# A hybrid decoder layer: attention turned to stationary probabilities, with selection planes from a DRAM scratch

## The chip, the cores and the metric

The kernel runs on all 8 cores of one Trainium2 chip. Each core takes one of the eight sequences of the batch, and no core talks to another. The metric is the device time of the slowest core, in microseconds (us).

## The reference, cut to what matters

One decoder layer on 2,048 positions of width 1,024: a SwiGLU block, a layer norm, two token mixers side by side (attention and a gated short convolution) with gates and an output projection, a layer norm, a second SwiGLU block, a layer norm. The change touches the attention alone. It has 8 heads of width 128 and cuts the keys into 8 blocks of 256. A query sees its own block causally and, of the earlier blocks, the three whose mean key has the largest product with it:

```
k_mean = mean(kb, axis=3)
gate = where(past, q . k_mean, -inf)
_, sel = top_k(gate, 3)
...
p = softmax(concat([s_sel, s_own]))
out = p_sel @ v_sel + p_own @ v_own
```

## The kernel before, in words

The sequence is worked off in four tiles of T = 512 positions (t = 0 to 3), and each tile goes through the whole layer: ffn(1), a layer norm, mixer(t), a layer norm, ffn(2), a layer norm and the store. All activations lie transposed, features on the partitions. Weights come as panels through a ring of six slots, loaded by POOL's DMA queue in the order of their use; a slot is loaded again when the matmuls on it are done. SP's queue loads the f32 input of a tile (xf) and stores the output (outT, eight stores of 256 KB a tile).

Each engine works off one list in order. The class Prog notes which tile an operation reads and writes and puts the semaphore waits in. So the order in which the Python code emits operations is the order of each engine's queue, and an operation that waits holds all behind it on its engine.

In mixer(t) (L510) the projections K, Q and V come first. KT holds the keys of all positions so far, VV the values, hT the queries of the tile (hT[:, h]) and later the results (hT[:, 8 + h] of the attention, hT[:, 16 + c] of the convolution). In tiles 2 and 3 (need_sel) a selection follows: 32 small matmuls give each query's products with the block means (L583), VectorE adds a mask for blocks that aren't past (L587), finds the top 8 of 8 for each head and 128 queries with 32 MAX8 (L590), and compares with the third (L591); selb holds 1 or 0 with queries on the partitions.

The attention takes the keys in chunks kc of 128. emit_S (L662) computes the scores transposed, keys on the partitions and 512 queries along the free axis; ScalarE writes their exp as bf16 to PT (L670); VectorE multiplies with a triangle where chunk and queries lie on the diagonal (L674) and, in tiles 2 and 3, with the plane of the block (L677, L680). A plane is a head's 0 or 1 for one block and 512 queries, the same on all 128 partitions. make_plane (L639) builds it with four matmuls, whose weights are a column of selb repeated 128 times and whose moving operand is the identity, and VectorE copies it from PSUM (L650). emit_PV (L686) has V as weights and PT moving (512 columns), and once more with a matrix of ones as weights (L695), which gives the row sums on all partitions. After a head's last chunk ScalarE computes the reciprocal of the sums by Ln and Exp (L700, L701) and VectorE multiplies (L702). PV runs two chunks behind the scores (LOOK = 2). Scores, outputs and sums have two PSUM banks each; in tiles 2 and 3 one bank is for planes and one for the convolution.

Between the chunks the loop calls conv_gen, which has five pieces for each of 8 channel groups: three matmul groups of eight (with VectorE's copy and product behind two of them), and VectorE's taps. There are 40 pieces; one is called every max(1, jobs // 40) steps, and what is left is called after the loop. Then come the gates and the two output projections (GA and PP), on hT.

Of the kernel before, what the change touches and what calls it, by code (L numbers as in the profile page):

```python
# [9 lines left out]
F32 = mybir.dt.float32  # L10
# [19 lines left out]
NSLOT = int(os.environ.get("K_NSLOT", "6"))  # L30
SLOTF = 3072
NSCR = 8
# [5 lines left out]
class Prog:  # L38
# [60 lines left out]
    def dma(self, queue, semkey, fn, reads=(), writes=()):  # L99
# [7 lines left out]
        for t in writes:  # L107
            self.lastw[t] = (semkey, v)
            self.readers[t] = {}

# [160 lines left out]
def build_nc(ntiles=NT, stop=None):  # L271
# [5 lines left out]
    outT = nc.dram_tensor("outT", [D, S], F32, kind="ExternalOutput").ap()  # L277
    xTv = xT.rearrange("(c p) s -> p c s", p=128)
    oTv = outT.rearrange("(c p) s -> p c s", p=128)

    with ExitStack() as es:
        def sb(name, shape, dt):
# [4 lines left out]
                   ["slot%d" % i for i in range(NSLOT)] + ["st%d" % c for c in range(8)]  # L287
# [4 lines left out]
        VV = sb("VV", [128, S // 128, D], BF16)  # L292
# [9 lines left out]
        onesb = sb("onesb", [128, 128], BF16)  # L302
# [9 lines left out]
        PT = [sb("PT%d" % i, [128, T], BF16) for i in range(4)]  # L312
        planes = sb("planes", [128, 7, T], BF16)
        Gm = sb("Gm", [128, 256], F32)
        top8 = sb("top8", [128, 32, 8], F32)
# [3 lines left out]
        pbk = [es.enter_context(nc.psum_tensor("pb%d" % i, [128, T], F32)) for i in range(8)]  # L319
# [4 lines left out]
        ps_S = RR([0, 1])  # L324
        ps_O = RR([2, 3])
        ps_D = RR([4, 5])
        ps_P = RR([6, 7])
        scr_rr = RR(range(NSCR))
        pt_rr = RR(range(4))
# [17 lines left out]
        P.op("pool", lambda e: e.memset(onesb[:], 1.0), writes=["onesb"])  # L347
# [34 lines left out]
        def mm_group(bank, W, col0, ncol_stride, rhs_chunks, nk, wtok, rtoks, m=128):  # L382
            def fn(e):
                ins = None
                for k in range(nk):
                    ins = e.matmul(pbk[bank][:, :], lhsT=W[:, k * ncol_stride + col0:k * ncol_stride + col0 + m],  # L386
                                   rhs=rhs_chunks(k), start=(k == 0), stop=(k == nk - 1))
# [3 lines left out]
        def wide_mm(specs, rhs_k, rtok_k, nk=8):  # L391
            for k in range(nk):
                def fn(e, k=k):
                    ins = None
                    for (bank, W, wt, col0, stride) in specs:
                        ins = e.matmul(pbk[bank][:, :], lhsT=W[:, k * stride + col0:k * stride + col0 + 128],  # L396
# [15 lines left out]
        def layer_norm(li, want_bf16, after_chunk=None):  # L412
# [3 lines left out]
            P.op("pe", lambda e: e.matmul(pbk[b1][:, :], lhsT=onesf[:], rhs=acc1[:], start=True, stop=True),  # L416
                 reads=["onesf", "acc1"], writes=[PS(b1)])
            P.op("pe", lambda e: e.matmul(pbk[b2][:, :], lhsT=onesf[:], rhs=acc2[:], start=True, stop=True),
# [4 lines left out]
            P.op("dve", lambda e: e.tensor_scalar(out=mean[:], in0=pbk[b1][:, :], scalar1=1.0 / D, scalar2=None, op0=ALU.mult),  # L423
                 reads=[PS(b1)], writes=["acc1"])
            P.op("dve", lambda e: e.tensor_tensor(out=scr[si][:], in0=mean[:], in1=mean[:], op=ALU.mult), reads=["acc1"], writes=[SC(si)])
            P.op("dve", lambda e: e.scalar_tensor_tensor(out=var[:], in0=pbk[b2][:, :], scalar=1.0 / D, in1=scr[si][:],
# [407 lines left out]
```

How the kernel before makes its waits and increments, by code:

```python
        def run(engobj, name):  # L118
            for need, fn, inc in P.streams[name]:
                for k, v in need:
                    engobj.wait_ge(P.semh[k], v)
                if fn is None:
                    continue
                ins = fn(engobj)
                ins.then_inc(P.semh[inc[0]], inc[1])
```

## Time and profile before

| what | value |
|---|---|
| median of 3 runs | 2070.59 us (2070.36 to 2071.28) |
| the profiled execution, its span on the slowest core | 2070.3 us |
| spans of all cores | 2067.2 to 2070.3 us |
| TensorE matmul busy | 1807.1 us (87%) |
| VectorE, ScalarE busy | 889.3 us (43%), 609.8 us (29%) |
| mean granted clock of TensorE | 0.956 of full speed |

The profiled execution gives its span, from the first instruction to the last, which is within 0.3 us of the median. In the profile PE is TensorE's matmuls, PEld its weight loads, DVE VectorE, ACT ScalarE, POOL GpSimd and SP the sync engine. L386 is line 386 of the kernel above, where the projections' matmul groups are all recorded. "x8" is a count. A matmul's booked time includes the pipeline behind its last column, so the times of matmuls that follow each other overlap.

### The profile page before, as it was taken

To read this page: it belongs to the slowest core of one execution; us is meant where nothing else is said; L and a number is where in the kernel's file an instruction comes from. 1 tells how busy PE (TensorE), PEld (TensorE's weight loads), DVE (VectorE), ACT (ScalarE), POOL (GpSimd) and SP (SyncE) were. 2 spreads that over 40 slices of the span, in tenths; PEclk is the share of its full clock that TensorE was granted. 3 is DMA by queue.
4 is the path that set the end of the run, shared out by engine and by line. 5 is a ranking of instruction groups with operands and counts; after the bars stand their busy time and mean duration, and the time that the engine had idled before them with its cause. 6 is when DMAs were issued, how large, how long until landed. Compare 5 with 4: busy or idle time off the path is not lost.

```text
span 2070.3 us, 26556 instructions; the slowest of 8 cores (2067.2 to 2070.3 us)
## 1 busy us (share of the span) xinstructions
PE 1807.1 (87%) x8589; PEld 837.5 (40%) x8752; DVE 889.3 (43%) x1578; ACT 609.8 (29%) x1008; POOL 234.4 (11%) x478
## 2 busy tenths in 40 slices
PE   5979897998989997998987888989899868889796
PEld 2435443443435443443434343434344433434342
DVE  0144636234244526234154675441513457754415
ACT  1114323213132433313132344241311424442412
POOL 1101110111101110111101000101111100001110
PEclk9999998999999998999998999989999989999898
DMA  9977785999959466899969223949999552138593
GB/s 177 160 130 112 120 128 89 151 167 181 180 95 163 83 104 100 136 168 178 181 110 147 48 37 59 148 78 169 164 194 170 85 94 37 22 60 145 81 170 83
DMA packets 70949, 253.83 MB, mean 123 GB/s; under 512 B 7200, under 2 KB 11296, under 8 KB 70816
## 3 DMA queue, kind: packets, MB, share of 16 engines
q0 software_dynamic: 61760, 234.91, 70.2%
q1 hardware_dynamic: 9056, 17.22, 3.1%
q8 instruction: 75, 1.23, 0.2%
q14 instruction: 58, 0.48, 0.1%
HBM read 478.59 MB, written 8.39 MB: 235 GB/s over the span
## 4 chain that ended last, share of the span: by engine, by line
PE 77%; DVE 11%; issue 5%; ACT 4%; DMA 1%; DVEq 0%; ACTq 0%; POOL 0%; POOLq 0%
PE pb L386 63%; PE pb L396 5%; PE pb L561 3%; PE pb L693 2%; PE pb L695 2%; PE pb L667 2%; DVE planes L650 1%; ACT PT L670 1%; DVE acc L409 1%; DVE scr L440 1%; PE pb L645 1%; DVE PT L680 1%; DMA ring<-wpk 1%; DVE xf L758 1%; PE pb L416 1%
## 5 line engine op out<-in xcount | busy, mean ns | idle before, releaser
L386 PE MATMUL pb<-xb,ring 128*128 128x512 bf16 x4142 | 946.1, 384 | 49.6 <-DMA ring<-wpk 24.7
L386 PEld LDWEIGHTS pb<-xb,ring 128*128 128x128 bf16 x4224 | 414.8, 99 | 554.1 <-issue 77.8
L386 PE MATMUL pb<-hT,ring 128*128 128x512 bf16 x2131 | 474.3, 379 | 18.1 <-DVE hT L497 8.4
L365 POOL DMA_DIRECT2D ring<-wpk x400 | 212.6, 532 | 1448.2 <-PE pb L386 1097.4
L386 PEld LDWEIGHTS pb<-hT,ring 128*128 128x128 bf16 x2176 | 212.1, 98 | 275.2 <-issue 21.3
L497 DVE TENSOR_TENSOR hT<-scr,pb 128x512 bf16<-128x512 f32 x176 | 119.3, 687 | 474.9 <-PE pb L386 425.1
L670 ACT ACTIVATE PT<-pb 128x512 bf16<-128x512 f32 (+1 forms) x320 | 167.5, 532 | 272.0 <-PE pb L667 180.7
L495 ACT ACTIVATE scr<-pb 128x512 f32<-128x512 f32 x176 | 102.9, 598 | 415.7 <-PE pb L386 407.1
L396 PE MATMUL pb<-xb,ring 128*128 128x512 bf16 x376 | 103.1, 440 | 63.3 <-ACT xb L445 62.5
L408 ACT ACTIVATE scr<-xf 128x512 f32<-128x512 f32 x84 | 53.1, 632 | 271.1 <-DVE xf L505 231.0
L505 DVE SCALAR_TENSOR_TENSOR xf<-pb,xf 128x512 f32<-128x512 f32 x64 | 44.3, 692 | 189.5 <-PE pb L386 187.0
L693 PE MATMUL pb<-PT,VV 128*128 128x512 bf16 (+3 forms) x311 | 107.7, 346 | 15.9 <-DVE PT L674 6.2
L667 PE MATMUL pb<-hT,KT 128*128 128x512 bf16 (+3 forms) x306 | 106.3, 348 | 6.2 <-ACT PT L670 5.1
L695 PE MATMUL pb<-PT,onesb 128*128 128x512 bf16 (+3 forms) x315 | 109.4, 348 | 1.1 <-ACT PT L670 0.6
L396 PEld LDWEIGHTS pb<-xb,ring 128*128 128x128 bf16 x384 | 41.7, 110 | 130.2 <-issue 98.1
L645 PE MATMUL pb<-identb,selb 128*128 128x128 bf16 x384 | 39.7, 230 | 59.0 <-DVE planes L650 34.1
L680 DVE TENSOR_TENSOR PT<-PT,planes 128x512 bf16<-128x512 bf16 x160 | 66.3, 422 | 32.5 <-ACT PT L670 32.0
L445 ACT ACTIVATE xf<-xf,vecs 128x512 f32<-128x512 f32 x96 | 71.6, 806 | 20.1 <-DVE xf L453 20.0
L650 DVE CAST planes<-pb 128x512 bf16<-128x512 f32 x96 | 66.4, 692 | 19.7 <-PE pb L645 10.2
L744 DVE TENSOR_TENSOR scr<-scr,pb 128x512 f32<-128x512 f32 x32 | 22.0, 688 | 116.7 <-PE pb L386 116.7
L453 DVE TENSOR_TENSOR xf<-scr,nmr 128x512 f32<-128x512 f32 x96 | 65.0, 688 | 0.0
L440 DVE TENSOR_TENSOR scr<-xf,rstd 128x512 f32<-128x512 f32 x96 | 65.0, 687 | 0.0
(66 smaller groups left out, 997.2 us busy)
## 6 DMA issues: line engine op xcount, KB each, us to landing
ring<-wpk POOLq DMA_DIRECT2D x304, 512.0 KB, 9.9
ring<-wpk POOLq DMA_DIRECT2D x64, 704.0 KB, 14.3
ring<-wpk POOLq DMA_DIRECT2D x32, 768.0 KB, 17.5
xf<-xT SPq DMA_DIRECT2D x4, 2048.0 KB, 32.9
outT<-xf SPq DMA_DIRECT2D x32, 256.0 KB, 11.6
xb<-xT POOLq DMA_DIRECT2D x4, 1024.0 KB, 17.9
cstf<-cst SPq DMA_DIRECT2D x1, 384.0 KB, 4.7
vecs<-vec SPq DMA_DIRECT2D x1, 48.0 KB, 1.8
```

Of the source, the lines that this page charges most:

```text
L365: return e.dma_start(out=ring[slot][:, 0:F], in_=src)
L386: ins = e.matmul(pbk[bank][:, :], lhsT=W[:, k * ncol_stride + col0:k * ncol_stride + col0 + m], rhs=rhs_chunks(k), start=(k == 0), stop=(k ...
L396: ins = e.matmul(pbk[bank][:, :], lhsT=W[:, k * stride + col0:k * stride + col0 + 128], rhs=rhs_k(k), start=(k == 0), stop=(k == nk - 1))
L440: P.op("dve", lambda e, c=c, s1=s1: e.tensor_tensor(out=scr[s1][:], in0=xf[:, c, :], in1=rstd[:], op=ALU.mult), reads=[("xf", c), "rstd"], ...
L495: P.op("act", lambda e, bg=bg, si=si: e.activation(out=scr[si][:], in_=pbk[bg][:, :], func=AF.Silu), reads=[PS(bg)], writes=[SC(si)])
L497: P.op("dve", lambda e, bu=bu, si=si, j=j: e.tensor_tensor(out=hT[:, j, :], in0=scr[si][:], in1=pbk[bu][:, :], op=ALU.mult), reads=[SC(si) ...
L650: P.op("dve", lambda e, n=n, bp=bp: e.tensor_copy(out=planes[:, n, :], in_=pbk[bp][:, :]), reads=[PS(bp)], writes=[("pl", n)])
L667: P.op("pe", lambda e: e.matmul(pbk[bs][:, q0:T], lhsT=KT[:, h, kc * 128:(kc + 1) * 128], rhs=hT[:, h, q0:T], start=True, stop=True), read ...
L670: P.op("act", lambda e: e.activation(out=PT[pi][:, q0:T], in_=pbk[bs][:, q0:T], func=AF.Exp, scale=SCALE), reads=[PS(bs)], writes=[("PT", ...
L680: P.op("dve", lambda e: e.tensor_tensor(out=PT[pi][:, :], in0=PT[pi][:, :], in1=planes[:, n, :], op=ALU.mult), reads=[("PT", pi), ("pl", n ...
L693: e.matmul(pbk[bo][:, q0:T], lhsT=VV[:, kc, h * 128:(h + 1) * 128], rhs=PT[pi][:, q0:T], start=first, stop=last, skip_group_check=True)
L695: return e.matmul(pbk[bd][:, q0:T], lhsT=onesb[:], rhs=PT[pi][:, q0:T], start=first, stop=last, skip_group_check=True)
```

## The change

PV is turned: 128 queries of PT are the weights, and V of one head with a column of ones behind it (129 columns, of 130 that are kept) moves, so that the output has queries on the partitions and the sum of the row in column 128. The output of all heads goes to the same two banks (O4, banks 4 and 5). After a head, VectorE takes the reciprocal and multiplies into obuf (finish), four transposes turn it back (flip), and ScalarE copies it to hT.

Two chunks, one block n of 256 keys, are taken together: up to 1,024 columns of scores in a pair of PSUM banks, one exp, one product with the triangle for both, and one with the plane, which is read twice. The order of the blocks is the own two first, then the past ones. PV runs three blocks behind the scores.

The planes are no longer built by matmuls. selb is transposed by four matmuls, copied by ScalarE, and stored to a DRAM scratch (64 rows of 512 bf16); SP's queue loads a row for each head and block to all 128 partitions, into eight slots, each reloaded after its use. The gate's Gm and top8 lie in PT[0]'s place. The convolution has banks 6 and 7 in all tiles, which flip uses too, and its pieces are spread over the loop's steps by their share. NSCR, the count of f32 scratches, goes from 8 to 7.

The core of the diff (the rest changes only how PSUM banks are named):

```diff
-NSCR = 8
+NSCR = 7
+NPT = 4
+NPL = 8
+VW = 130
...
+    seld = [nc.dram_tensor("seld%d" % i, [NH * 8, T], BF16, kind="Internal").ap() for i in range(2)]
...
-        VV = sb("VV", [128, S // 128, D], BF16)
+        VV = sb("VV", [128, S // 128, NH, VW], BF16)
...
-        P.op("pool", lambda e: e.memset(onesb[:], 1.0), writes=["onesb"])
+        P.op("pool", lambda e: e.memset(VV[:, :, :, HD:VW], 1.0), writes=["vones"])
...
+                sb_ = 6
+                spv = pbk[sb_].bitcast(BF16)
+                def tfn(e):
+                    ins = None
+                    for sub in range(4):
+                        ins = e.transpose(out=spv[0:64, sub * 128:(sub + 1) * 128],
+                                          in_=selb[:, sub * 8:(sub + 1) * 8, :].rearrange("p a b -> p (a b)"), identity=identb[:])
+                    return ins
+                P.op("pe", tfn, reads=["selb", "identb"], writes=[PS(sb_)])
+                P.op("act", lambda e: e.copy(out=selT[0:64].rearrange("p a b -> p (a b)"), in_=spv[0:64, 0:T]),
+                     reads=[PS(sb_)], writes=[("ob", 1)])
+                P.dma("sp", "seldl", lambda e: e.dma_start(out=seld[t - 2], in_=selT[0:64].rearrange("p a b -> p (a b)")),
+                      reads=[("ob", 1)], writes=["seld"])
...
-            def make_plane(h, n):
...
+            uses = [(h, n) for h in range(NH) for n in [2 * t] + list(range(2 * t))] if need_sel else []
+            pslot = {u: i % NPL for i, u in enumerate(uses)}
+            pstate = {"next": 0}
+            def load_plane():
+                if pstate["next"] < len(uses):
+                    h, n = u = uses[pstate["next"]]
+                    pstate["next"] += 1
+                    i = pslot[u]
+                    P.dma("sp", "pl%d" % i, lambda e: e.dma_start(out=planes[:, i, :], in_=seld[t - 2][h * 8 + n].partition_broadcast(128)),
+                          reads=["seld"], writes=[("pl", i)])
+            for _ in range(NPL):
+                load_plane()
...
+            def regions(n):
+                if n == 2 * t + 1:
+                    return [(2 * n, 0, 256), (2 * n + 1, 256, 384)], 384
+                if n == 2 * t:
+                    return [(2 * n, 0, 0), (2 * n + 1, T, 128)], T + 384
+                return [(2 * n, 0, 0), (2 * n + 1, T, 0)], 2 * T
+            def emit_S(h, n):
...
+                    for kc, c0, q0 in regs:
+                        ins = e.matmul(pp[g][:, c0:c0 + T - q0], lhsT=KT[:, h, kc * 128:(kc + 1) * 128], rhs=hT[:, h, q0:T],
+                                       start=True, stop=True)
...
+                P.op("act", lambda e: e.activation(out=PT[pi][:, 0:width], in_=pp[g][:, 0:width], func=AF.Exp, scale=SCALE),
+                     reads=banks, writes=[("PT", pi)])
...
+                        w = two
+                        pl = planes[:, i, :].rearrange("p (o b) -> p o b", o=1).to_broadcast([128, 2, T])
+                    P.op("dve", lambda e: e.tensor_tensor(out=w, in0=w, in1=pl, op=ALU.mult),
+                         reads=[("PT", pi), ("pl", i)], writes=[("PT", pi)])
+                    load_plane()
...
+            O4 = pp[2][:, :].rearrange("p (s c) -> p s c", c=256)
+            def emit_PV(h, n, pi):
...
+                    for kc, col, sub, first in mms:
+                        ins = e.matmul(O4[:, sub, 0:HD + 1], lhsT=PT[pi][:, col:col + 128], rhs=VV[:, kc, h, 0:HD + 1],
+                                       start=first, stop=True, skip_group_check=True)
...
+            def finish(h):
+                i = ob_rr.next()
+                P.op("dve", lambda e: e.reciprocal(out=rec[i][:], in_=O4[:, :, HD:HD + 1]), reads=[PS(4), PS(5)], writes=[("rec", i)])
+                P.op("dve", lambda e: e.tensor_tensor(out=obuf[i][:], in0=O4[:, :, 0:HD], in1=rec[i][:].to_broadcast([128, 4, HD]), op=ALU.mult),
+                     reads=[PS(4), PS(5), ("rec", i)], writes=[("ob", i)])
+                return i
+            def flip(h, i):
+                b = conv_banks.next()
+                v = pbk[b].bitcast(BF16)
...
+                        ins = e.transpose(out=v[:, sub * 128:(sub + 1) * 128], in_=obuf[i][:, sub, :], identity=identb[:])
...
+                P.op("act", lambda e: e.copy(out=hT[:, 8 + h, :], in_=v[:, 0:T]), reads=[PS(b)], writes=[HT(8 + h)])
...
-            jobs = [(h, kc) for h in range(NH) for kc in range(nkc)]
-            every = max(1, len(jobs) // NPIECE)
-            LOOK = 2
+            order = [2 * t + 1, 2 * t] + list(range(2 * t))
+            jobs = [(h, n) for h in range(NH) for n in order]
+            LOOK = 3
...
+                    emit_PV(h, n, made[step - LOOK])
+                    if n == order[-1]:
+                        todo.append((step + 2, h, finish(h)))
+                while done * len(jobs) < (step + 1) * NPIECE:
                     next(conv_it, None)
+                    done += 1
+                if todo and todo[0][0] <= step:
+                    flip(*todo.pop(0)[1:])
```

## Rows read from the trace of the kernel before

**Rows 1.** The page's head: span, and busy time of each engine.
```profile
span 2070.3 us, 26556 instructions; the slowest of 8 cores (2067.2 to 2070.3 us)
...
PE 1807.1 (87%) x8589; PEld 837.5 (40%) x8752; DVE 889.3 (43%) x1578; ACT 609.8 (29%) x1008; POOL 234.4 (11%) x478
```

**Rows 2.** Stretches table, the attention stages of tiles 0 to 3; columns first.
```profile
core 0: us, PE busy (x) PEld busy (x) DVE busy (x) ACT busy (x) POOL busy (x), PEclk, DMA share, GB/s
199.00:266.80 67.80, 60.31 (x293) 27.73 (x297) 42.26 (x89) 22.90 (x49) 8.77 (x25) 0.97 0.69 115
649.50:734.60 85.10, 78.56 (x381) 35.47 (x388) 43.23 (x88) 39.63 (x78) 8.83 (x25) 1.00 0.57 98
1120.50:1274.50 154.00, 118.56 (x671) 56.10 (x682) 104.56 (x243) 60.71 (x113) 9.38 (x25) 0.93 0.31 54
1661.00:1844.20 183.20, 141.98 (x817) 66.30 (x834) 126.80 (x289) 77.54 (x142) 9.00 (x25) 0.94 0.26 44
```

**Rows 3.** The chain that ended last: start, us, what.
```profile
49.11 10.74 PE pb L386 x49
```

**Rows 4.** Timeline of tile 3's start: start, us, engine, line, operation.
```profile
1661.04 0.94 PE L583 MATMUL pb<-kmT,hT 128*128 128x8 bf16 x32 [1.05 <-DVE VV L572]
...
1662.62 8.64 DVE L590 MAX8 top<-Gm 128x8 f32<-128x8 f32 x32
...
1672.05 0.59 PE L645 MATMUL pb<-identb,selb 128*128 128x128 bf16 x4 [10.06 <-DVE selb L591]
1672.74 0.69 DVE L650 CAST planes<-pb 128x512 bf16<-128x512 f32 x1 [0.95 <-PE pb L645]
...
1682.02 3.62 PE L386 MATMUL pb<-xb,ring 128*128 128x512 bf16 x8 [0.22 <-issue]
```

**Rows 5.** Stretches table, tile 3's start; columns as in rows 2.
```profile
1672.00:1682.00 10.00, 4.08 (x28) 2.63 (x30) 4.25 (x7) 0.00 (x0) 0.00 (x0) 0.50 0.73 134
1682.00:1686.00 4.00, 3.98 (x11) 1.46 (x11) 1.28 (x3) 0.60 (x1) 0.00 (x0) 0.51 0.01 4
1686.00:1700.00 14.00, 12.03 (x71) 5.45 (x69) 9.82 (x20) 6.58 (x12) 1.17 (x3) 1.00 0.17 26
```

**Rows 6.** Waits in tile 3's loop, 1681.5 to 1844.2: total us, times, longest.
```profile
PEld pb L693 <- issue: 19.6, 35, 1.5
...
PE pb L645 <- DVE planes L650: 14.2, 20, 1.7
```

**Rows 7.** Timeline of TensorE inside tile 3's loop.
```profile
1740.14 0.38 PE L645 MATMUL pb<-identb,selb 128*128 128x128 bf16 x4 [0.32 <-DVE planes L650]
```

**Rows 8.** Groups by shape, tile 3: busy us, mean ns, idle before and releaser.
```profile
L670 ACT ACTIVATE PT<-pb 128x512 bf16<-128x512 f32 x104 | 61.0, 596 | 88.6 <-PE pb L667 53.4 <-PE pb L645 23.4 <-PE pb L695 3.6
...
L693 PE MATMUL pb<-PT,VV 128*128 128x512 bf16 x102 | 38.6, 378 | 7.0 <-DVE PT L680 5.5 <-DVE PT L674 1.0
...
L693 PEld LDWEIGHTS pb<-PT,VV 128*128 128x128 bf16 x128 | 12.4, 97 | 24.4 <-issue 19.6
...
L670 ACT ACTIVATE PT<-pb 128x128 bf16<-128x128 f32 x8 | 2.2, 278 | 5.4 <-PE pb L667 4.5 <-DVE PT L674 0.4
...
L667 PE MATMUL pb<-hT,KT 128*128 128x128 bf16 x8 | 1.8, 219 | 0.2
```

**Rows 9.** Groups by line, VectorE, tile 3: busy us, mean ns, idle before.
```profile
L680 DVE TENSOR_TENSOR PT<-PT,planes 128x512 bf16<-128x512 bf16 x96 | 39.4, 422 | 18.8 <-ACT PT L670 18.4
L650 DVE CAST planes<-pb 128x512 bf16<-128x512 f32 x56 | 38.8, 692 | 11.4 <-PE pb L645 6.0 <-DVE PT L680 0.5
L674 DVE TENSOR_TENSOR PT<-PT,trib 128x128 bf16<-128x128 bf16 x32 | 6.8, 220 | 1.8 <-ACT PT L670 1.4
...
L702 DVE TENSOR_TENSOR hT<-pb,scr 128x512 bf16<-128x512 f32 x7 | 4.8, 692 | 1.2 <-ACT scr L701 0.9
```

**Rows 10.** Instructions on the output tensor: issue ns, min, median, max; landings.
```profile
L806 SPq DMA_DIRECT2D outT<-xf x32: 332/332/354, 479.9 to 2067.8; - x32
...
DMA to landing us min/median/max: 2.0/11.6/15.1
```

**Rows 11.** The page's DMA parts: queues, and issues by size.
```profile
q1 hardware_dynamic: 9056, 17.22, 3.1%
...
xf<-xT SPq DMA_DIRECT2D x4, 2048.0 KB, 32.9
```

**Rows 12.** Stretches table of the convolution's tiles alone, tile 3: VectorE busy.
```profile
1661.00:1844.20 183.20, 32.84 (x48) 0.94 0.26 44
```

**Rows 13.** Timeline of TensorE at the end of tile 0's attention stage.
```profile
254.17 1.89 PE L386 MATMUL pb<-xb,ring 128*128 128x512 bf16 x8
...
259.06 7.03 PE L386 MATMUL pb<-xb,ring 128*128 128x512 bf16 x24 [3.00 <-DVE hT L635]
```

More of the change, by code:

```diff
@@ L1 @@
-import os
 from contextlib import ExitStack
@@ L109, in dma, with join @@
             self.readers[t] = {}
+    def join(self, dst, srcs):
+        r = self.readers.setdefault(dst, {})
+        for s in srcs:
+            found = dict(self.readers.get(s, {}))
+            if self.lastw.get(s) is not None:
+                k, v = self.lastw[s]
+                found[k] = max(v, found.get(k, 0))
+            for k, v in found.items():
+                r[k] = max(v, r.get(k, 0))
     def final_wait(self, eng, semkeys):
@@ L311, in build_nc @@
         uhalo = sb("uhalo", [128, 8, 2], F32)
[L312 to L315, printed above, removed]
+        PT = [sb("PT%d" % i, [128, 2 * T], BF16) for i in range(NPT)]
+        gbuf = PT[0].ap().bitcast(F32)
+        Gm = gbuf[:, 0:256]
+        top8 = gbuf[:, 256:512].rearrange("p (a b) -> p a b", b=8)
+        planes = sb("planes", [128, NPL, T], BF16)
+        obuf = [sb("obuf%d" % i, [128, 4, 128], BF16) for i in range(2)]
+        rec = [sb("rec%d" % i, [128, 4, 1], F32) for i in range(2)]
+        selT = obuf[1]
         selb = sb("selb", [128, 32, 8], BF16)
@@ L513, in mixer @@
             specs = []
-            NWK = int(os.environ.get("K_NWK", "3"))
+            NWK = 3
             if NWK:
@@ new lines, in mixer, with fn @@
+            O4 = pp[2][:, :].rearrange("p (s c) -> p s c", c=256)
+            opened = {}
+            def emit_PV(h, n, pi):
+                regs, _ = regions(n)
+                mms = []
+                for kc, c0, q0 in regs:
+                    for sub in range(q0 // 128, 4):
+                        first = (h, sub // 2) not in opened
+                        opened[(h, sub // 2)] = True
+                        mms.append((kc, c0 + sub * 128 - q0, sub, first))
+                def fn(e):
+                    ins = None
+                    for kc, col, sub, first in mms:
+                        ins = e.matmul(O4[:, sub, 0:HD + 1], lhsT=PT[pi][:, col:col + 128], rhs=VV[:, kc, h, 0:HD + 1],
+                                       start=first, stop=True, skip_group_check=True)
+                    return ins
+                P.op("pe", fn, reads=[("VV", n // 2, h // 2, n % 2), ("PT", pi), "vones"], writes=[PS(4), PS(5)])
```

167 lines of the change are left out of this document (64 added, 103 removed).

## The prediction

> **What bounds the kernel now.** I read the page's head first: the span is 2070.3 us and TensorE is the busiest engine [rows 1]. The span and the median of the runs, 2070.6 us, differ by 0.3 us, which I add at the end. The change touches only the four attention stages, so I cut them out: from the last V projection to the first matmul of the gates they last 67.8, 85.1, 154.0 and 183.2 us, 490.1 in all [rows 2]. In tile 3 TensorE is booked 142.0 of 183.2 us, VectorE 126.8, ScalarE 77.5, and the DMA share is 0.26. Booked matmul time counts a pipeline's tail, so I count columns instead: 49 matmuls of 512 columns take 10.74 us in the chain [rows 3], 0.216 us each, 0.42 ns a column.
>
> In tile 3 the code issues per head 7,424 columns of scores and 14,848 of PV (V and ones), and in all 192 convolution matmuls and 56 planes of 512 columns: 25.0 + 50.1 + 41.4 + 12.1 = 128.6 us. The rest is waiting, of two kinds. At the start TensorE stands 10.06 us for the top-8 chain (32 MAX8, 8.64 us); then seven planes go out one by one, so that the first convolution group starts at 1682.02, 21 us into the stage, and takes 3.62 us for 8 matmuls [rows 4]. The granted clock there is half (0.50 and 0.51 in these stretches) [rows 5]. Within the loop TensorE waits 14.2 us for plane copies, and V's weight loads stand 19.6 us behind issue [rows 6].
>
> **PV with the probabilities as weights.** A full 128x512 block cost two matmuls of 512 columns (0.43 us). It becomes four pairs of a load and 129 columns. Priced: four plane matmuls of 128 columns, each with its own load, take 0.38 us [rows 7], of which the last one's own 219 ns [rows 8] is pipeline, so 0.055 us a pair. One weight load alone is booked at 97 ns [rows 8], which bounds a pair from above if the load cannot run under the matmul before; from below, 129 columns at 0.42 ns are 0.054. I take 0.055, since that row has the same shape. Pairs per head are 16t+10 in tile t: 10, 26, 42, 58.
>
> The Trainium skill, "TensorE: Matmul & The Clock Gate", section "Back-to-back issue gap", gives some 81 ns per matmul of 128 columns in a real stream of loads and matmuls. By that the 1,088 pairs would cost 28 us more and the total would be about 1972; the row says 55 ns, for weights that stood ready long before.
>
> **Planes.** 96 groups of four matmuls and 96 copies of 692 ns on VectorE [rows 9] go, 66 us of VectorE. For them come per tile four transposes, one ScalarE copy, one 64 KB store, and 40 and 56 loads of 128 KB. SP issues each in about 0.33 us [rows 10]; its queue has nothing else between the tile's xf load and its stores, and eight planes are in hand, more than one head ahead. A load waits for the mask that frees its slot, and behind it stand only later planes. Landing: 256 KB stores took 2.0 us at best, 11.6 median [rows 10]; 2 MB of xf took 32.9 us, 2.1 us per 128 KB [rows 11]; the hardware queue's 17.22 MB took 3.1% of 16 engines, 0.5 us per 128 KB. The masks need one per 2 us, so I cost the supply in the loop at nothing.
>
> **Masks and exp.** Masks cost 422 ns for 512 columns, 220 for 128 [rows 9]: 0.153 us plus 0.526 ns a column, so 0.69 for 1,024, 0.42 for the own block and 0.29 for each of two triangles. If the repeated plane operand loses the bf16 rate, the f32 row (692 for 512) gives 1.23. I take the former; both operands are still dense bf16. Exp: 596 and 278 ns [rows 8] give 0.83 ns a column, 1.02 us for 1,024, 0.91 for 896, 0.49 for 384. Ln and the second exp go; a copy of 512 (about 0.6 us) comes.
>
> **Sum per head.** TensorE, tiles 0 to 3: scores 0.54, 1.40, 2.27, 3.13; PV 0.55, 1.43, 2.31, 3.19; three convolution groups 5.18; the turn back (four transposes) 0.22. Totals 6.5, 8.2, 10.0, 11.7 us. VectorE: convolution 32.84/8 = 4.1 [rows 12], triangles 0.58, finish 0.9 (an f32 multiply of 512 at 0.69 and a reciprocal of four elements, about 0.2), in tiles 2 and 3 masks of 3.2 and 4.6: 5.6, 5.6, 8.8, 10.2. ScalarE at most 8.1. So TensorE leads, with VectorE close.
>
> **The new wait.** There is now one set of sums for all heads, in banks 4 and 5. The next head's first PV waits until VectorE has finished the last head, and ahead of that on VectorE's queue stands the mask of the score block just issued. In tile 3 no convolution piece falls on that step: from the end of the group before, scores 0.43 with a tail of 0.16 (378 ns booked for 216 [rows 8]), exp 1.02, mask 0.69, finish 0.9, and three hand-offs between engines of 0.1 (from a plane's matmuls to its copy, 1672.64 to 1672.74 [rows 4]) make 3.5 us, under which TensorE has 1.3 us of work (two scores, one PV). The stall is 2.2 us, seven times. In tile 2 a convolution group falls in and 0.5 is left; in tile 1, with no mask, 0.8. In tile 0, three groups on two banks wait for VectorE's last convolution step, about 1.1 per head. Loops: 60.7, 71.4, 83.3, 109.2 us. The last blocks' drain has no convolution left to cover it: 2 us per tile.
>
> **The start.** The 11.2 us to the selection stay. Then 0.6 transposes, 1.7 for a first group at half clock (3.62 against 1.89 [rows 4, 13]), and the planes: copy, store, load. TensorE has four blocks of scores, the first PV and three groups to do, some 8.8 us. Store and load take 4.0 us by the best landing and 23 by the median; the DMA share is still 0.73 in that stretch [rows 5]. I take 2 us of wait, range 0 to 14. Start: 15.5 us.
>
> Stages after: 62.7, 73.4, 100.8 and 126.7, together 363.6, which is 126.5 less. 2070.3 - 126.5 + 0.3 = **1944 us**. Costed at nothing: one scratch fewer, because seven cover FFN pieces that come every 3.5 us (16 matmuls) and are free again after an activation and a product; the ones column's fill on POOL, once.
>
> **Rivals.**
> - *Weights don't run ahead.* Every pair at a load's own 97 ns: 1,088 x 0.042 = 46 us, 1990. Against it: the back-to-back row [rows 7]. For it: these weights are fresh from VectorE. 0.09.
> - *Masks at the f32 rate.* VectorE rises to 11.4 and 13.9 us per head, about a head's whole time: 27 us more, 1971. 0.06.
> - *Waiting remains as it was.* The loops run at 78% of TensorE's dense time as tile 3's does now (25.0 + 50.1 + 41.4 and the 49 planes left, 10.6, in the 162.2 us from 1682.02 on), because the finish chain outgrows its estimate. A stall over 3 us would cost the clock as well: after 3.00 us of idling in tile 0 a run of 24 matmuls took 7.03 us, 1.7 more than 24 x 0.216 and a tail, where eight just before took 1.89 [rows 13]. Loops 373 in place of 325: with the drains in that figure about 1984. 0.11.
> - *Planes set the pace: slower.* Each load reads one kilobyte row 128 times, which no row shows. If 128 KB take P us one after another, tiles 2 and 3 take 96P in place of 192.5; the gain is gone at P = 3.3. At the stores' median landing, 5.8 us per 128 KB, it is 557 us, in all 2309. That would also be the case where the load is not spread over the engines. For it: 11.6 us per store; against: 2.0 at best, and a share of 0.17 in the loop [rows 5]. 0.08.
>
> The Trainium skill, "DMA: Bandwidth & Descriptors", section "Anatomy of one DMA", puts a DMA at 2.0 us plus its bytes at 436 GB/s. Served one at a time the planes would take 2.3 us each by it, 221 us in all, an estimate of 1973. The best store [rows 10] agrees with the size of that; several in flight would hide it.
>
> **The numbers.** Forecast 0.64, on its own 1912 to 1968: dense TensorE work alone (291 plus 27 us of starts) is the floor, 1898. The rest is 0.02 for no net change. The range takes in bounds and rivals up to 1992, from 1908. Faster by over 0.2% (about what a measurement of this kernel can tell): 0.64 + 0.09 + 0.06 + 0.11 = 0.90; same 0.02; slower 0.08.
>
> **What would show it.** Right: PV pairs 55 ns apart; 1,024-column masks at 0.69 and exps at 1.02 us; no wait for planes after a tile's first; one TensorE gap of about 2 us per head in tile 3; stages near 63, 73, 101 and 127 us. Wrong: pairs at 80 to 98 ns, masks at 1.2, SP's loads landing over 2 us apart, or half clock inside the loop.

## The result and the profile after

The changed kernel takes 2022.7 us in the median against 2070.65 for the kernel before; the ratio is 0.9746, 95% interval 0.9731 to 0.9762. Some executions of a kernel have the cores of a die at a lower granted clock and take some 2 to 15% longer; they are in the medians but in no ratio, and of runs 8 and 9 below only one and two are without it, so that these have no interval. It is faster, as forecast, but 1944 us and the range to 1992 were wrong. The profiled execution took 2016.57 us. The page's head, which answers to [rows 1]:

```profile
span 2015.0 us, 26090 instructions; the slowest of 8 cores (2002.0 to 2015.0 us)
...
PE 1750.3 (87%) x8952; PEld 835.8 (41%) x8952; DVE 809.9 (40%) x1354; ACT 561.1 (28%) x818; POOL 230.4 (11%) x478
```

The four attention stages, here cut from the first score product (tiles 2 and 3: from the gate's products) to the last turn back, in the stretches table that answers to [rows 2] (PEclk is the granted clock: 1.00 is full, 0.50 is half clock):

```profile
core 7: us, PE busy (x) PEld busy (x) DVE busy (x) ACT busy (x) POOL busy (x), PEclk, DMA share, GB/s
197.99:282.96 84.97, 62.00 (x339) 30.40 (x337) 43.03 (x81) 14.12 (x23) 7.77 (x25) 0.87 0.56 97
669.03:745.53 76.50, 68.56 (x499) 37.97 (x497) 43.31 (x81) 30.19 (x39) 7.76 (x25) 1.00 0.63 107
1129.95:1250.53 120.58, 89.48 (x695) 50.96 (x693) 72.18 (x155) 46.44 (x56) 9.61 (x25) 0.93 0.63 113
1636.32:1788.98 152.66, 114.30 (x853) 63.83 (x854) 80.89 (x170) 60.95 (x72) 7.73 (x25) 0.89 0.50 101
```

Forecast were 62.7, 73.4, 100.8 and 126.7 us: the stages are 434.7 instead of 363.6. All else is 2015.0 - 434.7 = 1580.3 us, as before (2070.3 - 490.1 = 1580.2). So the whole miss of this execution, 71.1 us, lies in the stages: 22.3, 3.1, 19.8 and 26.0. Tile 0's stage is even 17 us longer than before the change. In tiles 0, 2 and 3 TensorE waits, and its granted clock is 0.87 to 0.93.

The durations of the new operations are as forecast. Tile 3's loop, by shape, answers to [rows 8, 9]:

```profile
L697 ACT ACTIVATE PT<-pp 128x1024 bf16<-128x1024 f32 x42 | 41.5, 1030 | 45.7 <-PE pp L692 45.5 <-DVE cvs L655 0.2
L732 PE MATMUL pp<-VV,PT 128*128 128x129 bf16 x392 | 31.7, 221 | 17.9 <-DVE obuf L740 15.4 <-DVE PT L712 2.6
...
L712 DVE TENSOR_TENSOR PT<-PT,planes 128x1024 bf16<-128x1024 bf16 x41 | 27.5, 686 | 35.1 <-ACT PT L697 35.1
```

The waits tell where a good part of the 71 us is. TensorE's longest in tiles 0, 2 and 3 (us in total, times, longest):

```profile
PE pp L401 <- DVE hT L659: 18.3, 7, 3.3
...
PE pp L615 <- DVE selb L606: 10.0, 1, 10.0
PE pp L401 <- DVE hT L659: 9.3, 6, 1.6
PE pp L732 <- DVE PT L712: 6.9, 5, 2.2
PE pp L732 <- DVE obuf L740: 3.3, 7, 0.5
...
PE pp L732 <- DVE obuf L740: 15.4, 7, 2.3
PE pp L615 <- DVE selb L606: 10.4, 1, 10.4
PE pp L732 <- DVE PT L712: 5.3, 9, 2.1
PE pp L401 <- DVE hT L659: 3.5, 6, 0.6
```

L401 is a convolution group that waits for L659, the last product of the channel before; L732 is PV, waiting for the finish (L740) or a mask (L712). The finish waits are the forecast ones (7 x 2.2 in tile 3, 7 x 0.5 in tile 2). Of the 31.1 us on L659 it had 8.8, all in tile 0. And a wait can cost more than its length. TensorE's timeline around one of tile 3's:

```profile
1702.52 1.89 PE L401 MATMUL pp<-xb,ring 128*128 128x512 bf16 x8
1704.24 0.59 PE L692 MATMUL pp<-hT,KT 128*128 128x512 bf16 x2
1704.67 0.62 PE L732 MATMUL pp<-VV,PT 128*128 128x129 bf16 x8
1705.13 0.59 PE L692 MATMUL pp<-hT,KT 128*128 128x512 bf16 x2
1707.91 0.33 PE L732 MATMUL pp<-VV,PT 128*128 128x129 bf16 x3 [2.19 <-DVE obuf L740]
1708.08 2.96 PE L401 MATMUL pp<-xb,ring 128*128 128x512 bf16 x8
1710.84 1.06 PE L692 MATMUL pp<-hT,KT 128*128 128x512 bf16 x2
```

After 2.19 us of idling the same eight matmuls take 2.96 us instead of 1.89, and the two scores after them 1.06 instead of 0.59: about 1.5 us more behind this wait. It isn't so each time. Behind five of tile 3's seven finish waits, of 2.19 us each, the group of eight is slow (2.96 to 3.45 us). Behind the other two it isn't, and one of them is the longest of all:

```profile
1691.97 0.33 PE L732 MATMUL pp<-VV,PT 128*128 128x129 bf16 x3 [2.25 <-DVE obuf L740]
1692.14 1.89 PE L401 MATMUL pp<-xb,ring 128*128 128x512 bf16 x8
```

So the length of the wait alone doesn't decide; what else does is not shown here. The line with eight PV pairs, 0.62 us, gives a pair as (0.62 - 0.221)/7 = 0.057 us.

### The profile page after: what moved, and what is told of

Its sections match the earlier page's. It is cut to its first block, busy times and chain, and to the rows that moved or that the text cites. A ratio compares the mean times of both kernels' runs of the same rounds, so it can differ in the third digit from the quotient of the medians.

```text
span 2015.0 us, 26090 instructions; the slowest of 8 cores (2002.0 to 2015.0 us)
## 1 busy us (share of the span) xinstructions
PE 1750.3 (87%) x8952; PEld 835.8 (41%) x8952; DVE 809.9 (40%) x1354; ACT 561.1 (28%) x818; POOL 230.4 (11%) x478
## 4 chain that ended last, share of the span: by engine, by line
PE 78%; DVE 10%; issue 4%; ACT 4%; DMA 2%; DVEq 0%; ACTq 0%; POOL 0%; SPq 0%; POOLq 0%
PE pp L401 65%; PE pp L411 5%; PE pp L576 3%; PE pp L732 2%; PE pp L692 2%; ACT PT L697 2%; DVE acc L424 1%; DVE scr L455 1%; DMA ring<-wpk 1%; DVE xf L818 1%; DVE obuf L740 1%; ACT L444 1%; PE pp L431 1%; DVE hT L659 1%; DMA planes<-seld 1%
## 5 line engine op out<-in xcount | busy, mean ns | idle before, releaser
L401 PE MATMUL pp<-xb,ring 128*128 128x512 bf16 x4224 | 962.3, 388 | 67.8 <-DVE hT L659 31.1
L401 PEld LDWEIGHTS pp<-xb,ring 128*128 128x128 bf16 x4224 | 416.0, 99 | 576.5 <-issue 113.9
L401 PE MATMUL pp<-hT,ring 128*128 128x512 bf16 x2176 | 476.8, 379 | 15.8 <-DVE hT L512 8.4
L401 PEld LDWEIGHTS pp<-hT,ring 128*128 128x128 bf16 x2176 | 212.0, 98 | 275.4 <-issue 21.4
L512 DVE TENSOR_TENSOR hT<-scr,pp 128x512 bf16<-128x512 f32 x176 | 119.1, 687 | 471.7 <-PE pp L401 427.5
L510 ACT ACTIVATE scr<-pp 128x512 f32<-128x512 f32 x176 | 102.8, 598 | 414.1 <-PE pp L401 414.0
L697 ACT ACTIVATE PT<-pp 128x1024 bf16<-128x1024 f32 (+2 forms) x160 | 138.6, 900 | 177.9 <-PE pp L692 172.2
L411 PE MATMUL pp<-xb,ring 128*128 128x512 bf16 x384 | 102.3, 435 | 62.4 <-ACT xb L460 62.4
L732 PE MATMUL pp<-VV,PT 128*128 128x129 bf16 x1088 | 89.4, 224 | 37.1 <-DVE obuf L740 24.9
L732 PEld LDWEIGHTS pp<-VV,PT 128*128 128x128 bf16 x1088 | 73.2, 100 | 74.0 <-issue 53.3
L411 PEld LDWEIGHTS pp<-xb,ring 128*128 128x128 bf16 x384 | 41.3, 109 | 129.1 <-issue 96.2
L692 PE MATMUL pp<-hT,KT 128*128 128x512 bf16 (+1 forms) x320 | 87.6, 358 | 2.8 <-ACT PT L697 2.8
L712 DVE TENSOR_TENSOR PT<-PT,planes 128x1024 bf16<-128x1024 bf16 (+1 forms) x96 | 61.0, 643 | 61.3 <-ACT PT L697 45.0
## 6 DMA issues: line engine op xcount, KB each, us to landing
xf<-xT SPq DMA_DIRECT2D x4, 2048.0 KB, 30.8
```

The source lines that it names most:

```text
L401: ins = e.matmul(pbk[bank], lhsT=W[:, k * ncol_stride + col0:k * ncol_stride + col0 + m], rhs=rhs_chunks(k), start=(k == 0), stop=(k == nk ...
L411: ins = e.matmul(pbk[bank], lhsT=W[:, k * stride + col0:k * stride + col0 + 128], rhs=rhs_k(k), start=(k == 0), stop=(k == nk - 1))
L510: P.op("act", lambda e, bg=bg, si=si: e.activation(out=scr[si][:], in_=pbk[bg], func=AF.Silu), reads=[PS(bg)], writes=[SC(si)])
L512: P.op("dve", lambda e, bu=bu, si=si, j=j: e.tensor_tensor(out=hT[:, j, :], in0=scr[si][:], in1=pbk[bu], op=ALU.mult), reads=[SC(si), PS(b ...
L692: ins = e.matmul(pp[g][:, c0:c0 + T - q0], lhsT=KT[:, h, kc * 128:(kc + 1) * 128], rhs=hT[:, h, q0:T], start=True, stop=True)
L697: P.op("act", lambda e: e.activation(out=PT[pi][:, 0:width], in_=pp[g][:, 0:width], func=AF.Exp, scale=SCALE), reads=banks, writes=[("PT", ...
```

## Experiments

Times are of the profiled executions, stages those of the slowest core, cut as above (the first expectations cut slightly otherwise: 84.6, 120.5 and 154.0 us for the changed kernel's tiles 0, 2 and 3). Each later kernel stands on the ones named.

| kernel | us | ratio to before, interval | stages of tiles 0 to 3 |
|---|---|---|---|
| changed | 2016.57 | 0.9746 (0.9731, 0.9762) | 85.0, 76.5, 120.6, 152.7 |
| 1 flip without a turn | 1998.23 | 0.9644 (0.9627, 0.9661) | 71.0, 76.8, 110.9, 152.1 |
| 2 mask behind finish | 2002.57 | 0.9724 (0.9667, 0.9781) | 84.9, 76.5, 121.0, 134.5 |
| 3 = 1 and 2 | 1974.64 | 0.9612 (0.9546, 0.9678) | 71.1, 76.8, 107.0, 132.5 |
| 4 constant planes | 2014.07 | 0.9725 (0.9710, 0.9741) | 82.3, 76.3, 118.4, 149.8 |
| 5 = 3, early selection | 1973.17 | 0.9522 (0.9507, 0.9538) | 71.1, 76.8, 117.3, 141.8 |
| 6 = 3, tile 0 | 1955.59 | 0.9449 (0.9432, 0.9465) | 56.6, 70.5, 110.8, 129.1 |
| 7 = 5 and 6, front channel | 1958.43 | 0.9444 (0.9424, 0.9464) | 56.6, 70.5, 130.1, 141.1 |
| 8 = 6, refill held | 1986.35 | none | 56.6, 70.5, 128.8, 140.5 |
| 9 = 5, 6, refill held | 1961.67 | none | 56.6, 70.5, 128.4, 140.6 |
| 10 = 9, let go in steps | 1942.86 | 0.9379 (0.9364, 0.9394) | 56.6, 70.5, 114.7, 133.6 |
| 11 = 6, let go in steps | 1972.26 | 0.9500 (0.9481, 0.9518) | 56.6, 70.5, 115.5, 133.9 |
| 12 = 6, two banks | 1963.05 | 0.9488 (0.9468, 0.9509) | 62.7, 70.5, 113.1, 129.2 |

In 5, 7, 9 and 10 the stages of tiles 2 and 3 begin with three V panels (10.6 us) that stand ahead of the stage in the others. The executions behind the ratios of 2 and 3 spread, over 22 and 25 us, so for these two the reading goes by the stages of the one that was profiled. In runs 1 to 4 the stages gain 4 to 5 us more than the kernel; in part that is half clock behind the cut (in run 3 the 10 us behind tile 2's stage ran at 0.79, in the changed kernel at 1.00). A stage that an edit doesn't touch moves by up to 2.7 us between runs (tile 0 in run 4, tile 2 in run 12).

**1. The flip without a turn.**

```diff
-                b = conv_banks.next()
+                b = conv_banks.items[conv_banks.i % 2]
```

> The flip uses the convolution bank that is next in turn but takes no turn, so that a channel's first group no longer lands on the bank that the channel's last product frees. Theory (the flip's extra turn is what makes TensorE wait for the last product of the convolution): the waits of L401 on L659, 31.1 us in all, fall under 3 us; tile 0's attention stage goes from 84.6 to 64 to 69 us (its 18.3 us of waits and what the half clock adds behind them), tile 2's from 120.5 to 107 to 112, tile 3's from 154.0 to 149 to 152, the kernel by 30 to 40 us, to about 0.981 to 0.985 of the changed kernel's time (1976 to 1987 us). Rival (the wait only moves: VectorE is late with everything, and the same groups wait for the first product or the copy instead): waits of the same sum at other lines, stages within 3 us, kernel within 5 us.

Measured: the kernel gains 18.3 us, tile 0's stage 14.0, tile 2's 9.7. Waits of L401 on L659 are gone in tiles 2 and 3; in tile 0 they go from 18.3 to 11.4 only:

```profile
PE pp L401 <- DVE hT L659: 11.4, 7, 2.0
PE pp L732 <- DVE obuf L740: 4.1, 1, 4.1
```

The theory holds for tile 2 and for the part of tile 0 that goes. With the flip's turn a channel takes four turns on two banks, so its first group meets the bank of the last product; with three, its second group does, a group later. That rest is the wait that the prediction had priced, at 1.1 us a head, here 1.6. The 4.1 us are the drain, untouched. My 30 to 40 us were too much, and tile 0's stage missed its 64 to 69.

**2. The mask behind the finish.** The products with triangle and plane move from emit_S to mask_S:

```diff
+                if step < len(jobs):
+                    mask_S(*jobs[step], made[step])
                 while done * len(jobs) < (step + 1) * NPIECE:
```

> The mask of the newest block is queued on VectorE behind the finish of the head before, not ahead of it. Theory (in tiles 2 and 3 the first PV of a head waits for a finish that stands behind a mask of 0.69 us, and the wait of up to 2.3 us also costs the clock): the wait of L732 on the finish goes from 15.4 us in tile 3 to 6 to 9 us, the granted clock of the stage rises from 0.89 to 0.92 or more, tile 3's stage falls from 154.0 to 141 to 147 us, tile 2's by 1 to 4, the kernel by 8 to 16 us. Rival A (the clock is low in tile 3 for another reason, the convolution or the start): the wait falls by as much, the clock stays at 0.89 and the stage falls by 6 to 8 us only. Rival B (the finish waits for its own PV and not for the mask): wait, stage and kernel stay within 2 us.

Tile 3's row in the stretches table, and the same place as in the timeline above:

```profile
1639.95:1774.43 134.48, 104.65 (x853) 60.47 (x854) 81.48 (x170) 60.89 (x72) 7.73 (x25) 0.95 0.57 115
```
```profile
1705.41 0.33 PE L734 MATMUL pp<-VV,PT 128*128 128x129 bf16 x3 [0.80 <-DVE obuf L742]
1705.58 1.89 PE L401 MATMUL pp<-xb,ring 128*128 128x512 bf16 x8
```

The finish wait goes from 15.4 to 5.7 us, 9.7 less, and the stage falls by 18.2. The same 853 records of matmuls are booked 104.65 us instead of 114.30: about half of the gain is the clock, 0.95 in place of 0.89. Behind a wait of 0.80 us the group takes 1.89 again. The theory holds in tile 3 and the gain is larger than it said; in tile 2 the finish wait goes too (3.3 us), but the waits on L659 grow from 9.3 to 11.3 and the stage gains nothing.

**3. Both.**

> Both edits, the flip without a turn and the mask behind the finish. Theory (two separate waits): the gains add, 40 to 55 us, kernel at about 1962 to 1977 us; tile 3's stage 136 to 144 us with a clock of 0.93 or more. Rival (they are one and the same wait of TensorE, taken by whichever of the two is later): the sum is that of the better one alone, about 35 us, 1980 us or more.

41.9 us, more than 18.3 + 14.0 (by stages 47.3 against 23.8 + 17.8). They are two waits; in tile 2 one had covered the other, since edit 2 alone left its stage at 121.0, and on top of edit 1 it brings 110.9 to 107.0. Tile 3's stage is even below the 136 to 144 expected, at a clock of 0.92 where 0.93 or more was.

**4. Constant planes.** All plane loads read one block, seldc, in place of seld[t - 2].

> The planes are read from a constant block of ones in DRAM that is written once at the kernel's start; this tile's selection is still computed, turned and stored, but the planes don't wait for the store to land (left out: the selection has no effect on the result, all earlier blocks count). Theory (in tiles 2 and 3 the head of the stage waits for the trip of the selection through DRAM, a store that lands in 7.2 and 5.2 us): the wait of PV on the first masks (6.9 and 5.3 us) falls to under 2 us each, tile 2's stage goes from 120.5 to 112 to 116, tile 3's from 154.0 to 147 to 150, the kernel by 9 to 14 us. Rival (the planes themselves are late, since the weight panels fill the DMA engines, and the store's landing is hidden behind them): waits fall by under 2 us, kernel within 4 us.

The rival holds: the waits on masks fall by 1.2 and 1.4 us and the kernel by 2.5, less than the 7 us over which the changed kernel's own executions spread. The DMA issues from 1129.6 to 1170 us, first here (KB each, median us to landing):

```profile
ring<-wpk POOLq DMA_DIRECT2D x3, 768.0 KB, 12.0
planes<-seldc SPq DMA_DIRECT2D x16, 128.0 KB, 9.9
seld<-obuf SPq DMA_DIRECT2D x1, 64.0 KB, 8.1
```

and in the changed kernel:

```profile
ring<-wpk POOLq DMA_DIRECT2D x3, 768.0 KB, 13.7
planes<-seld SPq DMA_DIRECT2D x15, 128.0 KB, 7.2
seld<-obuf SPq DMA_DIRECT2D x1, 64.0 KB, 7.2
```

Asked for 7 us earlier, the planes land no sooner in tile 2: VectorE's first wait for one is 6.7 us instead of 5.2. At that time the ring fetches panels of 768 KB. In tile 3 they come somewhat sooner, and the first wait is 2.4 us instead of 5.5.

**5. Selection early.** Gate and MAX8 chain are queued behind the first V panel, and V is evicted by ScalarE in tiles 2 and 3:

```diff
+                if need_sel and i == 1:
+                    choose()
                 W, wt = take_panel("VP", i)
...
-                    eng = "act" if sp == 0 else "dve"
+                    eng = "act" if sp == 0 or need_sel else "dve"
```

> On top of both edits (flip without a turn, mask behind the finish): in tiles 2 and 3 the gate products and the chain of MAX8 are queued behind the first V panel instead of behind all four, and V is evicted by ScalarE there; only the turn of the selection, its copy and its store stay ahead of the attention. Theory (the 10.0 and 10.4 us for which TensorE waits for the selection are idle time that three V panels of some 3.4 us each can cover, and the half clock behind them goes too): the wait for the selection falls under 1 us in both tiles, the stretch from the gate or the first S product to the last flip falls by 10 to 13 us in each, the kernel from 1974.6 to 1948 to 1956 us. Rival (the first planes are late by what the weight panels put on the DMA engines, so TensorE now waits for them instead): the wait on the first masks grows from 6.5 to 10 us or more in each tile, and the kernel gains under 12 us.

The rival holds. The 10 us of selection wait are gone in both tiles, and PV's waits on masks rise to 17.4 and 18.7 us. The timeline of tile 2's start, the lines of the store, the planes and their first user:

```profile
1120.00 0.50 SPq L627 DMA_DIRECT2D seld<-obuf  x1
...
1127.70 17.27 SPq L677 DMA_DIRECT2D planes<-seld  x10
...
1140.67 0.42 DVE L721 TENSOR_TENSOR PT<-PT,planes 128x512 bf16<-128x512 bf16 x1 [16.93 <-DMA planes<-seld]
```

The store is through 7.7 us after its issue, the first plane 13 us after that. That the idle 10 us had been the time in which the ring caught up is an inference here; runs 8 and 9 test it.

**6 and 12. Tile 0.**

```diff
-            conv_banks = RR([6, 7])
+            conv_banks = RR([6, 7, 1] if t == 0 else [6, 7])
-            LOOK = 3
+            LOOK = 2 if t == 0 else 3
-                while done * len(jobs) < (step + 1) * NPIECE:
+                while done * (len(jobs) + LOOK) < (step + 1) * NPIECE:
```

> On top of both edits: in tile 0 the convolution takes three banks instead of two (the bank that the one-bank last block leaves free), the PV products follow the S products by two jobs instead of three, and the convolution's pieces are spread over the closing steps too (that last one in all tiles). Theory (what is left in tile 0 is the wait of a channel's second group on the last product of the channel before, 11.4 us, and the drain of two heads behind the last convolution piece, 7 us): tile 0's stage falls from 71.1 to 57 to 62 us, the other stages by 0 to 1.5 each, the kernel from 1974.6 to 1961 to 1967 us. Rival (VectorE sets tile 0's pace, with 42.7 us of work in 71.1 and its dependent steps in a row): the wait moves to the finish or the flip, the stage stays over 67 us.

Better than expected. Tile 0's and tile 1's rows:

```profile
196.02:252.59 56.57, 52.67 (x332) 27.90 (x335) 40.97 (x79) 14.55 (x23) 8.90 (x25) 1.00 0.81 136
639.11:709.65 70.54, 66.78 (x490) 38.42 (x497) 43.81 (x81) 30.26 (x39) 8.68 (x25) 1.00 0.64 110
```

Full clock in tile 0, and in tile 1 the spreading brings 6.3 us that I had not expected: its seven finish waits fall from 5.9 to 0.2 us. Run 12 takes the third bank back (first line of the diff):

> The run with tile 0's edits, but with two banks for the convolution in tile 0 again, so that only the shorter lookahead and the spreading over the closing steps are left of them. Theory (two separate losses in tile 0, the wait for the bank and the drain): the bank wait of some 1.6 us a head comes back and the drain stays away, tile 0's stage 64 to 67 us, between 56.6 with both and 71.0 with neither, tile 1's stays at 70.5; kernel 8 to 10 us above 1955.6. Rival (the third bank does nothing and the order of the pieces did it all): tile 0's stage within 1.5 us of 56.6. Other rival (the third bank did it all, and the drain is hidden by nothing): stage 69 us or more.

62.7 us, 1.3 below the theory's range, and the kernel 7.5 above run 6: shorter lookahead and spreading bring 8.4 of the 14.5, the bank 6.1. Two edits with a gain each, then, but not two losses cleanly apart: in run 12 the finish wait of the drain, 4.1 us, is gone, and the waits of L401 on VectorE have also shrunk, from 11.4 us to 5.2, with two banks as before. The 8.4 us are about half drain and half bank wait.

**7. All of it, with a channel of the convolution first.** 5 and 6 together, and five next(conv_it) ahead of the loop in tiles 2 and 3.

> Both of these on top of both edits, and in tiles 2 and 3 one whole channel of the convolution ahead of the first S product, to cover the trip of the planes. Theory: the gains add, and the channel of some 5.7 us takes the place of the 6.5 us wait on the first masks in each tile; kernel 1928 to 1942 us, tile 2's stage from the first S product 85 to 92, tile 3's 112 to 120 us. Rival (less convolution is left for the handover between heads, so the finish wait grows by what the start gained, and the planes come no sooner): the front channel brings nothing, and the kernel is at the sum of the other two, 1936 to 1948 us.

Neither: 1958.43 us, within the spread of run 6. PV waits 19.7 and 16.4 us on masks, so the channel covered nothing. That its panel, used up early, makes the ring ask for one more just then is likely, but only argued.

**8 and 9. The refill held back.** From V on, the ring asks for no panel beyond the convolution's second, until the second channel takes its own:

```diff
+            if kind == "VP" and gi // len(SCH) >= 2:
+                st["cap"] = gi - idx + 6
+            elif kind == "CP" and idx == 1:
+                st["cap"] = total_panels
```

> On top of the kernel with both edits and tile 0's: in tiles 2 and 3 the weight panels for the third and later channels of the convolution are not requested during the V projection but only once the first channel is through; nothing else is moved. Theory (the selection's store lands late, and the planes behind it, because the ring refills its six slots with panels of 768 KB at that time): the store lands in under 4 us, the first waits on the masks (4.5 and 5.0 us) fall under 1 us in both tiles, each stage falls by 3 to 6 us, the kernel from 1955.6 to 1944 to 1950 us. Rival (the planes' trip is a chain of fixed latencies, store, then planes, then VectorE's masks): the waits stay within 1.5 us of 4.5 and 5.0, and the kernel stays within 3 us; or it loses by panels that now come late.

> The same with the gate products and the chain of MAX8 behind the first V panel. Theory (the early selection gained nothing because the planes then met the refill of the ring): with the refill held back the wait on the first masks stays under 3 us in each tile instead of 17.4 and 18.7, and the 10 us of selection wait in each tile are gained, kernel at 1924 to 1934 us. Rival (it is V's own panels and the first channels', or the trip's fixed latency, that the early selection runs into): waits on the first masks over 8 us, kernel at 1940 us or more.

Half right. In run 8 the store lands in 2.0 us and the first mask waits 0.89 us. Then the five panels go out at once, and later planes are late:

```profile
1114.14 32.38 SPq L675 DMA_DIRECT2D planes<-seld  x20
...
1118.41 0.42 DVE L719 TENSOR_TENSOR PT<-PT,planes 128x512 bf16<-128x512 bf16 x1 [0.89 <-DMA planes<-seld]
...
1120.24 2.71 POOL L380 DMA_DIRECT2D ring<-wpk  x5
...
1145.43 0.69 DVE L719 TENSOR_TENSOR PT<-PT,planes 128x1024 bf16<-128x1024 bf16 x1 [4.62 <-DMA planes<-seld]
```

Masks cost PV 13.1 and 13.5 us, and run 8 loses 30.8 us to run 6; run 9 misses its 1924 to 1934 the same way (13.8 and 13.7 us). So the ring's refill is what made the first planes late, and held back and let go at once it makes later ones late.

**10 and 11. Let go in steps.** One, two and two panels, with the second, third and fourth channel:

```diff
-            elif kind == "CP" and idx == 1:
-                st["cap"] = total_panels
+            elif kind == "CP" and gi // len(SCH) >= 2 and idx > 0:
+                st["cap"] = gi - idx + [2, 3, 5, 7][idx] if idx < 4 else total_panels
```

> As the run with the refill held back and the early selection, but the panels held back are let go one, two and two at a time, with the second, third and fourth channel, and not five at once. Theory (the plane reads and the panels share the DMA engines: in that run the store landed in 1.9 to 3.2 us and the first masks waited 4.2 us at most, and it was the burst of five panels of 768 KB, 3.9 MB, that made later planes late): the wait of PV on masks falls from 13.8 and 13.7 us to 2 to 5 in each tile, tile 2's stretch from the gate to the last flip from 128.4 to 112 to 119, tile 3's from 140.6 to 128 to 134, the kernel from 1961.7 to 1930 to 1942 us. Rival (plane reads of 1 MB at the start and 640 KB to 896 KB a head are themselves more than the queue carries beside any panel): waits over 8 us in each tile, kernel over 1950 us.

> The same way of letting the panels go, with the selection where the changed kernel has it. Theory: the first masks wait under 1 us, since the store lands in 2 us, and nothing is late behind it; waits of PV on masks 1 to 3 us in each tile instead of 4.5 and 5.0, kernel 1945 to 1953 us against 1955.6 with panels as they were. Rival (panels that are let go late keep the DMA engines busy beside the planes all the same, only later): masks wait 5 us or more in each tile, kernel 1955 us or more.

Run 10 is the fastest kernel of the study. Its waits of PV on masks and its two stages:

```profile
PE pp L744 <- DVE PT L725: 3.1, 5, 1.2
...
PE pp L744 <- DVE PT L725: 11.7, 10, 4.3
```
```profile
1086.84:1201.53 114.69, 97.22 (x791) 59.28 (x789) 70.31 (x154) 50.53 (x63) 9.55 (x27) 0.99 0.74 128
1578.34:1711.97 133.63, 114.22 (x951) 70.17 (x949) 81.08 (x170) 65.74 (x79) 9.89 (x27) 0.96 0.73 131
```

The theory's waits hold in tile 2, though there VectorE's own waits for planes now delay the finish too (7.3 us of finish waits against 3.2 in run 6). In tile 3, with seven planes a head, 11.7 us stay, which speaks for the rival there. The kernel is 0.9 us above the 1942 expected.

Run 11 is 16.7 us slower than run 6, and its slowest core, 0, misleads. It shows the waits on masks that the theory asked for, 1.3 and 0.6 us. But from 1623 us on it runs at a granted clock of 0.81 throughout tile 3's loop, neither full nor half clock, and so does core 1; the other six cores alternate between full and half. The same 30 us on cores 0 and 6, and core 6's waits on masks in tile 3:

```profile
1625.00:1655.00 30.00, 29.61 (x219) 18.03 (x221) 20.16 (x37) 16.80 (x20) 3.03 (x8) 0.81 0.96 169
1625.00:1655.00 30.00, 28.14 (x245) 17.75 (x250) 24.00 (x46) 18.22 (x22) 3.24 (x8) 1.00 0.87 171
```
```profile
PE pp L738 <- DVE PT L719: 13.1, 8, 5.7
```

On cores 2 to 7 PV waits 4.0 to 13.1 us on masks in tile 3, where run 6's cores wait 1.6 to 6.5. So low waits stand only beside the low clock, and the theory fails in tile 3: with the panels let go late, planes come late there all the same, as the rival has it. In tile 2 these cores wait 0.5 to 5.0 us for masks, but 5.3 to 6.4 for the finish (3.2 in run 6). Why cores 0 and 1 ran at 0.81 stays open.

## Why the prediction was wrong

**Right.** Pairs at 57 ns (forecast 55), exps at 1.03 us, masks at 0.69. The Trainium skill, "TensorE: Matmul & The Clock Gate", section "Back-to-back issue gap", had some 81 ns. The measurement, 57, decides for the row of four plane matmuls, so the rival "weights don't run ahead" falls, and so does that of masks at the f32 rate. Behind a tile's first few, planes were not waited for (VectorE waits for three in tile 2, 8.0 us, and for one in tile 3, 5.5 us). Finish waits came out at 5.9, 3.3 and 15.4 us against 5.6, 3.5 and 15.4 forecast, and the waits for the selection stayed.

**Wrong, step by step.** The sums of tiles 0 to 3 missed 22.3, 3.1, 19.8 and 26.0 us.

- "In tile 0, three groups on two banks wait for VectorE's last convolution step, about 1.1 per head", and no such wait in tile 2. The flip takes a fourth turn, so that each channel's first group meets the last product's bank. Taking the turn away is worth 14.0 us in tile 0 and 9.7 in tile 2 (run 1): the largest error. What stays in tile 0, 11.4 us, is the wait that was forecast at 8.8.
- "The last blocks' drain has no convolution left to cover it: 2 us per tile." In tile 0, with two blocks a head and PV three behind, two heads are still open when the convolution ends. TensorE then waits 4.1 us for the first finish and 0.9 for a flip's copy (run 3), with half clock behind. A shorter lookahead and pieces in the closing steps bring 8.4 us (run 12 against 3), of which about half is drain.
- "The stall is 2.2 us, seven times" was right, but "Loops: 60.7, 71.4, 83.3, 109.2 us" were summed at full clock. The price of half clock stood only in a rival, for stalls over 3 us; five of seven waits of 2.2 us already paid it. In tile 3 run 2 takes off 9.7 us of wait and 18.2 of stage. "Half clock inside the loop" was the prediction's own sign of being wrong, and it is what came.
- "I take 2 us of wait" at the start: PV's waits on masks are 6.9 and 5.3 us, since the DMA engines are filling the ring (run 8). What the late planes are worth shows within run 3, whose cores differ in tile 3 in little else. On core 0 the first mask waits 1.08 us and the stage takes 127.8; on core 5, the slowest, it waits 3.37 us, half clock follows, and the stage takes 132.5:

```profile
1637.41 0.61 PE L734 MATMUL pp<-VV,PT 128*128 128x129 bf16 x8 [1.08 <-DVE PT L715]
1640.99 0.92 PE L734 MATMUL pp<-VV,PT 128*128 128x129 bf16 x7 [3.37 <-DVE PT L715]
```

All of run 3's cores fall into these two kinds in tile 3: longest mask wait 0.8 to 1.1 us and stage 127.6 to 128.2, or 3.4 to 3.7 us and 132.5 to 132.6.

The terms do not make up the whole miss. Run 3 stands 6.2 and 5.8 us above the forecast in tiles 2 and 3, but the forecast contains finish waits of 3.5 and 15.4 us, of which run 3 has 0 and 5.7; against a sum with run 3's own finish waits it stands 9.7 and 15.5 us above. The late planes, with the half clock behind them, are some 3 to 5 us of that in each; the rest is not separated by a run. Run by run tile 0 goes 85.0, 71.1, 62.7 and tile 3 152.7, 132.5. That 62.7 is also tile 0's forecast is luck: run 12 has another lookahead than the kernel that was forecast, and waits of 5.2 us where 8.8 were summed.

**The rivals.** "Waiting remains as it was" named the right family, waits plus clock, with 0.11 and 1984 us, but for another cause (a finish chain that outgrows its estimate; it didn't). The median lies 39 us above it, as tile 0 became slower than before. "Planes set the pace" holds for the starts alone; its store price, between 2.0 and 11.6 us, was 2.0 with the ring held back and 7.2 without. The Trainium skill, "DMA: Bandwidth & Descriptors", section "Anatomy of one DMA", gives 2.0 us plus the bytes; it states that for DMAs issued by GpSimd, which the prediction doesn't say, and these were SP's. The store alone on the engines agrees with it all the same (2.0 us for 64 KB), the one beside the panels does not.

## What to carry to other kernels

Where two users share a rotation of buffers, write out which use meets which release over a whole period: one user more shifts every later one. Price a stall on TensorE of the length seen here (2 us and more) as its length plus the half clock that may follow it, and look first at what stands ahead of the awaited work on the other engine's queue. Idle time at a stage's start may be when prefetches catch up: before it is removed, ask what the DMA engines do in it. Where the slowest core's waits and clock don't fit the theory, read the other cores before explaining it.

## What the hardware showed that was not expected

- The granted clock can fall to half after waits of some 2.2 us: eight matmuls of 512 columns took 2.96 to 3.45 us behind five waits of 2.19 us in tile 3, but 1.89 behind two others, of 2.19 and 2.25, and 1.89 behind 0.80.
- A 64 KB store to DRAM landed in 2.0 us with the panels held back, and in 7.2 and 8.1 beside three panels of 768 KB. Planes of 128 KB landed in 3.6 us in the median of the changed kernel's 96, and in 13.9 in the median of the first eight of tile 2 in run 5.
- In run 11 two cores of one die ran tile 3's loop at a steady granted clock of 0.81, the other two cores of that die at full or half clock; eight matmuls of 512 columns took 2.27 us.
